# Group 0's tokens turned on TensorE, own engine orders for groups 0 and 1, and ScalarE's second conv half ahead of the squares

## The chip, the cores and the metric

One Trainium2 chip, one program on its 8 cores, each with its own 256 tokens and all the weights. The cores exchange nothing, so the time of a run is that of the slowest core, in device microseconds (us). Names: PE is TensorE, DVE is VectorE, ACT is ScalarE, POOL is GpSimd, SP is SyncE, which issues most loads.

## The reference

A decoder block over 2048 tokens of width 1024: RMSNorm, one input projection, two parallel mixers (mLSTM with a causal conv of width 4 on its queries and keys; gated linear attention, GLA), an output projection, cross-attention to 256 memory rows, a squared-ReLU MLP and a final norm. What matters here is the part ahead of a core's own tokens: both mixers carry a state through all earlier tokens.

```
q, k  = silu(causal_conv(h @ w_in[:, mq|mk]))            # mLSTM, 4 heads of 128
C_t   = f_t C_{t-1} + i_t k_t v_t^T ; n_t = f_t n_{t-1} + i_t k_t
S_t   = diag(a_t) S_{t-1} + k_t v_t^T                    # GLA, a = sigmoid(...)^(1/16)
```

All arithmetic is float32. A product is made of three passes of a split in two parts: hi*hi, lo*hi and hi*lo (`three`).

## The kernel before

Each core walks through the tokens before its own in seven groups of 256 (`g` = 0 to 6; `G_OWN` = 7 is its own), with zeros ahead of the first token. For a group it makes the mLSTM keys (`key_product`, two halves K01 and K23, 48 matmuls of 260 columns each), the GLA keys (`gla_key_product`, 48 of 256), the gates (`gate_product`, 16) and the decays z (`decay_product`), all from the transposed tokens `xt_hi`/`xt_lo`. The keys get the conv (`conv_in`, `conv_start` on ACT, `conv_taps` on DVE), a sigmoid (`conv_sigmoid` on ACT, `gated` on POOL), are turned (`turn_keys`) and multiplied with the normalised token rows (`sums`): G0 and G1 are the GLA sums, H0 to H3 the heads' sums, n the key sums, 12 matmuls of 512 columns for each G or H. DVE adds each to the carried sum in `px` (`add_gla`, `add_head`, `add_keys`).

Nothing plans the order: each engine has its program written out by hand, and semaphores tie them. PSUM is four pairs of banks, and `USES` lists who gets which pair in turn: `may_fill` makes PE wait until the pair's previous holder has been read. So `H2` of a group waits until DVE has read `G1`, and `H3` until it has read `G0`. PE runs in the order rbc (row scales spread over partitions), gates, cols (`turn_weights`), K01, then for g >= 2: turns, GLA keys, z, K23, sums of the group before. On DVE a group g >= 2 is: `rbc_out`, `split_rows`, `gate_rows` (gate sums and the row scans), `conv_in` and taps of half 0, decays, `conv_in` and `conv_taps` of half 1, then the additions with `next_scale` among them. On ACT `rows_squares(g + 1)` (squares of the next group's rows, for its norm) stands ahead of `conv_start` of half 1, on which `conv_taps` of half 1 waits.

At the start SP loads, in turn, a 260 KB slice of the transposed tokens (`xt_first`, 256 rows of 1040 bytes) and a 512 KB slice of the key weights (`wk`, 256 rows of 2 KB), four times; then the 1 MB of token rows (`tok`), the small constants, the gate weights (`wg`), the GLA key weights (`wgk`), rows 1 (`xr`), and group 1's transposed tokens, whose `raw` slots come free as `wgk` is split. ACT makes the hi part of each slice and DVE the lo part, and PE does all of the first column block over the eight row blocks before the next, so only the first 24 of 96 matmuls follow the loads.

Of the kernel before, what the change touches and what calls it, by code (L numbers as in the profile page):

```python
# [18 lines left out]
F32 = mybir.dt.float32  # L19
# [96 lines left out]
USES = []  # L116
USES += [("K010", 3, 1), ("K230", 2, 1), ("rbc0", 0, 1), ("gates0", 1, 1), ("gk0", 0, 1), ("z0", 3, 1)]
for _g in range(1, G_OWN + 1):

    _o = _g - 1  # L120
    USES += [(f"rbc{_g}", 2, 1), (f"gates{_g}", 1, 1), (f"cols{_o}", 2, 1), (f"K01{_g}", 3, 1)]
    if _g < G_OWN:
        if _g == 1:
            USES += [(f"gk{_g}", 0, 1), (f"z{_g}", 1, 1), (f"K23{_g}", 2, 1), (f"gkT{_o}", 3, 2), (f"KT{_o}", 1, 2)]
        else:
            USES += [(f"gkT{_o}", 2, 2), (f"KT{_o}", 0, 2), (f"gk{_g}", 1, 1), (f"z{_g}", 3, 1), (f"K23{_g}", 2, 1)]
# [4 lines left out]
    USES += [(f"G0{_o}", 2 if _g == 1 else 0, 1), (f"G1{_o}", 0 if _g == 1 else 1, 1),  # L131
             (f"H0{_o}", _a, 1), (f"H1{_o}", _b, 1), (f"H2{_o}", 1, 1), (f"H3{_o}", 0, 1), (f"n{_o}", _a, 1)]
# [25 lines left out]
def program(nc, A, out):  # L158
    ctx = ExitStack()
    with ctx:  # L160
# [19 lines left out]
        pad = sb("pad", [HEADS, 2, OWN])  # L180
        raw = sb("raw", [P, PAIRS, 2, COLS])
# [50 lines left out]
        ktw = sb("ktw", [P, TILES, COLS], F32, early)  # L232
        px = sb("px", [P, 2 + HEADS, D], F32, early)
        wg = sb("wg", [P, KT, G_ROWS], F32R, early)
        early.close()
        wg_raw = px[:, 0, 0:KT * G_PART].rearrange("p (k n) -> p k n", k=KT)
        xt_first = px[:, 2:5, :].rearrange("p a n -> p (a n)")[:, 0:KT * WIDE].rearrange("p (k n) -> p k n", k=KT)
# [78 lines left out]

        wg_in, gain_in, wg_zero, gates_added = (
            sem(n) for n in ("wg_in", "gain_in", "wg_zero", "gates_added"))
        rows_in = [sem(f"rows_in{k}") for k in range(2)]
        xt_first_in = [sem(f"xt_first_in{k}") for k in range(KT // 2)]  # L320
# [34 lines left out]

        def raw_pair_free(eng, n):

            if n < STREAM:
                kind, g, k = EARLY_PAIRS[n]
                if kind == "xt":  # L360
                    eng.wait_ge(xt_lo_ready, KT // 2 * g + k + 1)
                else:
                    eng.wait_ge(pre_lo, (KT if kind == "wgk" else 0) + 2 * k + 2)
# [35 lines left out]
        def _(sp):  # L399
# [77 lines left out]
        def _(pool):  # L477
# [6 lines left out]

            link(nc.gpsimd.memset(wa2[:], 0.0))
            nc.gpsimd.memset(wg_raw, 0.0).then_inc(wg_zero, 1)
            link(nc.gpsimd.memset(ident[:], 0.0))
            select(ident[:], [[-1, P]], 0, 1, 1.0, ALU.not_equal)
# [12 lines left out]
            def level_masks(levels):  # L501
                tmp = px[:, 5, 0:P]
# [16 lines left out]
            level_masks(range(0, 4))  # L519
# [14 lines left out]
            for g in range(G_OWN):  # L534
# [9 lines left out]
                if g == 0:  # L544
                    level_masks(range(4, LEVELS - 1))
# [57 lines left out]
        def _(act):  # L603
# [29 lines left out]
            def xt_high(g):  # L633
                for k in range(KT // 2):
                    n = EARLY_AT["xt", g, k]
                    raw_loaded(act, n)
                    if g and k == 0:
                        filled(act, f"K23{g - 1}" if g > 1 else "gk0")
                    run(xt_hi[:, 2 * k:2 * k + 2, :], raw[:, n % PAIRS, :, 0:WIDE], ACT.Copy).then_inc(xt_hi_ready, 1)

            def rows_squares(g):
                act.wait_ge(rows_in[g % 2], 16 * (g // 2 + 1))
# [40 lines left out]
            logs_and_exps()  # L683
            for k in range(KT // 2):
                act.wait_ge(xt_first_in[k], 16)
                two = slice(2 * k, 2 * k + 2)
                run(xt_hi[:, two, :], xt_first[:, two, :], ACT.Copy).then_inc(xt_hi_ready, 1)
                if k == 0:
                    act.wait_ge(gain_in, 16)
# [28 lines left out]
            for g in range(G_OWN):  # L718
                def weights():

                    act.wait_ge(row_max, g + 1)
                    if g:
                        filled(act, f"cols{g - 1}")
                    run(rows[:, R_W, :], rows[:, R_AA, :], ACT.Exp, bias=small4[:, S_NP:S_NP + 1])
                    run(small4[:, S_DEC:S_DEC + 1], small4[:, S_M:S_M + 1], ACT.Exp,
                        bias=small4[:, S_NP:S_NP + 1]).then_inc(row_exp, 1)

                if g:
                    if g == 1:
                        row_logs(g)  # L730
                        split_rows(g - 1)
                        weights()
                        decay_logs(g)
                    else:
                        split_rows(g - 1)
                        row_logs(g)
                    split_gla_keys(g - 1)
                    filled(act, f"KT{g - 1}", 2)
                    conv_start(f"K01{g}", 0, kc, HEADS)
                    split_keys(g - 1)  # L740
                else:
                    rows_squares(g + 1)
                    guess(("group", g + 1))
                    row_logs(g)
                    conv_start(f"K01{g}", 0, kc, HEADS)
                    conv_start(f"K23{g}", 1, kc, HEADS)
                    xt_high(g + 1)
                if g != 1:
                    weights()
                    decay_logs(g)  # L750
# [4 lines left out]
                if g:  # L755
                    rows_squares(g + 1)
                    conv_start(f"K23{g}", 1, kc, HEADS)
                    xt_high(g + 1)
# [4 lines left out]
                if g:  # L763
                    guess(("group", g + 1))
# [250 lines left out]
        def _(dve):  # L1015
# [49 lines left out]
            def gate_rows(g):  # L1065
# [9 lines left out]
                if g:  # L1075
                    weights_out(g - 1)
                else:
                    conv_in(f"K01{g}", g, 0)
                    conv_in(f"K23{g}", g, 1)
# [83 lines left out]
            for k in range(KT // 2):  # L1163
                dve.wait_ge(xt_hi_ready, k + 1)
                two = slice(2 * k, 2 * k + 2)
                tt(xt_lo[:, two, :], xt_first[:, two, :], xt_hi[:, two, :].bitcast(F32), ALU.subtract)\
                    .then_inc(xt_lo_ready, 1)
# [36 lines left out]
            def weigh_keys(g):  # L1204
                use = f"gkT{g}"
                for i in range(TILES):
                    dve.wait_ge(gt_hi_ready, TILES * g + i + 1)
                    tt(gt_lo[:, i, :], bank(use)[:, i, 0:256], gt_hi[:, i, :].bitcast(F32), ALU.subtract)\
                        .then_inc(free_of(use), 1)
                use = f"KT{g}"  # L1210
# [11 lines left out]
            def xt_low(g):  # L1222
                for k in range(KT // 2):
# [3 lines left out]
                    tt(xt_lo[:, two, :], raw[:, n % PAIRS, :, 0:WIDE], xt_hi[:, two, :].bitcast(F32), ALU.subtract)\  # L1227
                        .then_inc(xt_lo_ready, 1)
# [857 lines left out]
```

## Time and profile before

| | |
|---|---|
| Median of 3 runs | 793.07 us (788.52, 793.07, 880.7) |
| Profiled execution: span of the slowest core (core 3) | 785.6 us |
| Spans of the eight cores | 777.6 to 785.6 us |
| Busy: PE, DVE, ACT, POOL | 738.2, 562.7, 423.2, 145.5 us |
| TensorE's mean granted clock, core 3 | 0.983 |

The span runs from the first to the last instruction of a core. The profiled execution's own time has no row apart from it; the shortest run stands 2.9 us over the span and the median 7.5 us. In the timelines the first column is the start, the second how long the group of instructions took, and the brackets hold the engine's idle time before it and what ended that.

### The profile page before, as it was taken

Reading aid. Unit: us, or ns where it says so; the run is one execution under the profiler, and the core shown is the slowest. Engines: PE = TensorE matmul, PEld = TensorE weight load, DVE = VectorE, ACT = ScalarE, POOL = GpSimd, SP = SyncE. Lnnn points to the kernel's source line nnn. Section 1 sums busy time; section 2 is a strip of 40 time slices with the busy share of each in tenths; the row PEclk is TensorE's granted clock in tenths of the full one; section 3 lists DMA queues with packets and bytes.
Section 4 is the critical chain, followed back from the end, with each engine's and each line's share of the span. In section 5 each row is a group of like instructions: output and inputs, shape, how many; then the busy total and the mean of one; then the engine's idle time right before and its main releaser. Section 6 shows DMA issues by size and latency. Waiting matters only on the chain.

```text
span 785.6 us, 12446 instructions; the slowest of 8 cores (777.6 to 785.6 us)
## 1 busy us (share of the span) xinstructions
PE 738.2 (94%) x4946; PEld 671.4 (85%) x4946; DVE 562.7 (72%) x943; ACT 423.2 (54%) x758; POOL 145.5 (19%) x184
## 2 busy tenths in 40 slices
PE   1787799999999999999999999999999999999996
PEld 1777599898979797989988889899888999999985
DVE  2589877878788787898546878776757766665564
ACT  2665535354443545455645466565755865555552
POOL 5003604123241414064280001010000000000000
PEclk9999799999999999999997999999999999999999
DMA  8831211602021210425333533647445555566641
GB/s 130 229 83 54 54 55 13 97 1 79 31 55 55 55 55 1 161 57 160 107 108 109 160 108 109 194 147 221 137 142 180 176 184 190 185 205 190 188 158 54
DMA packets 53658, 91.88 MB, mean 117 GB/s; under 512 B 7424, under 2 KB 16736, under 8 KB 53472
## 3 DMA queue, kind: packets, MB, share of 16 engines
q1 hardware_dynamic: 53168, 89.51, 39.2%
q0 software_dynamic: 288, 1.57, 0.6%
q8 instruction: 39, 0.64, 0.3%
q14 instruction: 19, 0.16, 0.1%
q10 hardware_dynamic: 144, 0.00, 0.0%
HBM read 90.02 MB, written 1.05 MB: 116 GB/s over the span
## 4 chain that ended last, share of the span: by engine, by line
PE 57%; DVE 1%; ACT 0%; issue 0%; DVEq 0%
PE pair L1595 17%; PE pair L1596 17%; PE pair L1597 17%; PE pair L1878 1%; PE pair L1802 1%; PE pair L1817 1%; PE pair L1865 0%; PE pair L1892 0%; PE pair L1953 0%; PE pair L1896 0%; PE pair L1934 0%; PE pair L1933 0%; ACT rows L607 0%; PE pair L1910 0%; PE pair L1676 0%; PE pair L1948 0%
## 5 line engine op out<-in xcount | busy, mean ns | idle before, releaser
L1282 DVE SCALAR_TENSOR_TENSOR w_lo<-raw,gains,w_hi 128x512 fp32r<-128x512 f32 x176 | 132.9, 788 | 49.6 <-ACT w_hi L607 49.3
L607 ACT ACTIVATE w_hi<-raw,gains 128x512 fp32r<-128x512 f32 x176 | 121.2, 718 | 64.5 <-PE pair L1597 61.0
L1595 PE MATMUL pair<-xt_hi,w_hi 128*128 128x256 f32 (+1 forms) x384 | 108.1, 282 | 0.1
L1596 PE MATMUL pair<-xt_lo,w_hi 128*128 128x256 f32 (+1 forms) x384 | 107.9, 281 | 0.0
L1597 PE MATMUL pair<-xt_hi,w_lo 128*128 128x256 f32 (+1 forms) x384 | 107.7, 281 | 0.0
L1595 PE MATMUL pair<-xt_hi,wk_hi 128*128 128x260 f32 x256 | 77.1, 301 | 21.2 <-DVE wk_lo L1042 20.7
L1117 DVE SCALAR_TENSOR_TENSOR kc<-u,conv_w,kc 128x256 f32<-128x256 f32 x96 | 78.2, 849 | 17.7 <-ACT kc L607 16.5
L1280 DVE TENSOR_TENSOR w_lo<-raw,w_hi 128x512 fp32r<-128x512 f32 x80 | 54.9, 692 | 48.8 <-ACT w_hi L607 48.8
L607 ACT ACTIVATE w_hi<-raw 128x512 fp32r<-128x512 f32 x80 | 50.3, 631 | 55.0 <-PE pair L1597 55.0
L1597 PE MATMUL pair<-xt_hi,wk_lo 128*128 128x260 f32 x256 | 74.6, 291 | 0.0
L1596 PE MATMUL pair<-xt_lo,wk_hi 128*128 128x260 f32 x256 | 74.5, 291 | 0.0
L1595 PEld LDWEIGHTS pair<-xt_hi,w_hi 128*128 128x128 f32 x384 | 72.3, 188 | 0.7 <-issue 0.2
L1596 PEld LDWEIGHTS pair<-xt_lo,w_hi 128*128 128x128 f32 x384 | 72.3, 188 | 0.2
L1597 PEld LDWEIGHTS pair<-xt_hi,w_lo 128*128 128x128 f32 x384 | 72.4, 188 | 0.0
L1595 PEld LDWEIGHTS pair<-xt_hi,wk_hi 128*128 128x128 f32 x256 | 50.1, 196 | 22.6 <-DVE wk_lo L1042 21.6
L1595 PE MATMUL pair<-xn_hi,kt_hi 128*128 128x512 f32 x112 | 45.1, 402 | 11.1 <-DVE px L1159 7.8
L1596 PEld LDWEIGHTS pair<-xt_lo,wk_hi 128*128 128x128 f32 x256 | 50.3, 196 | 0.2
L1597 PEld LDWEIGHTS pair<-xt_hi,wk_lo 128*128 128x128 f32 x256 | 50.3, 197 | 0.0
L1595 PE MATMUL pair<-w_hi,hid_hi 128*128 128x512 f32 x128 | 49.8, 389 | 0.0
L1596 PE MATMUL pair<-w_lo,hid_hi 128*128 128x512 f32 x128 | 49.8, 389 | 0.0
L1597 PE MATMUL pair<-w_hi,hid_lo 128*128 128x512 f32 x128 | 49.8, 389 | 0.0
L1596 PE MATMUL pair<-xn_lo,kt_hi 128*128 128x512 f32 x112 | 44.3, 395 | 0.0
(332 smaller groups left out, 1908.7 us busy)
## 6 DMA issues: line engine op xcount, KB each, us to landing
raw<-in_w SPq DMA_DIRECT2D x64, 512.0 KB, 4.8
raw<-in_w_in SPq DMA_DIRECT2D x28, 512.0 KB, 4.9
raw<-in_xt SPq DMA_DIRECT2D x28, 260.0 KB, 3.7
tok<-in_xrows SPq DMA_DIRECT2D x4, 1024.0 KB, 4.9
xr<-in_xrows SPq DMA_DIRECT2D x4, 1024.0 KB, 4.9
raw<-in_wk_x SPq DMA_DIRECT2D x8, 512.0 KB, 4.4
raw<-in_w_out SPq DMA_DIRECT2D x8, 512.0 KB, 4.2
raw<-in_wq_x SPq DMA_DIRECT2D x8, 512.0 KB, 3.9
```

Of the source, the lines that this page charges most:

```text
L607: return nc.scalar.activation(to, src, func, **kw)
L1117: ins = stt(out=to[:, i, :], in0=u[:, i, 1 + j:1 + j + OWN], scalar=conv_w[:, j, kt0 + i:kt0 + i + 1], in1=to[:, i, :], op0=ALU.mult, op1= ...
L1280: ins = tt(w_lo[:, n % RING, :], src, hi, ALU.subtract)
L1282: ins = stt(out=w_lo[:, n % RING, :], in0=src, scalar=gains[:, gain, kt:kt + 1], in1=hi, op0=ALU.mult, op1=ALU.subtract)
L1595: mm(dst, left_hi, right_hi, start=start, stop=False, skip_group_check=True)
L1596: mm(dst, left_hi, right_lo, start=False, stop=False, skip_group_check=True)
L1597: return mm(dst, left_lo, right_hi, start=False, stop=stop, skip_group_check=True)
L1802: ins = transpose(bank(use)[:, t // 2, (t % 2) * OWN + i * P:(t % 2) * OWN + (i + 1) * P], src[:, i, kt * P:(kt + 1) * P], ident[:])
L1817: ins = transpose(both(use)[:, k * P:(k + 1) * P], px[:, j, kt * P:(kt + 1) * P], ident[:])
L1878: ins = mm(dst, z, z, start=True, stop=True)
```

## The change

Five things are done, no arithmetic is left out.

1. Group 0 has no transposed load. Its token rows come first, in two column halves, each followed by a slice of `wk`; TensorE turns them (16 turns of 128x128 into `XFa` and `XFb`), and ACT and DVE split from PSUM. The halo is set to zero. The separate `tok` load goes.
2. `first_keys` runs over row blocks outermost, with both halves (K01 and K23) in each, so all 96 matmuls follow the loads.
3. Groups 0 and 1 have own orders on PE, ACT and DVE. Group 1's transposed tokens get own buffers (`xt1_hi`, `xt1_lo`), are split before group 0's gates, and are loaded ahead of `xr`.
4. For g >= 2 ACT does `conv_start` of half 1 and `xt_high` ahead of `rows_squares`.
5. POOL's level masks move from the start to groups 2 to 5.

```diff
+USES = [("XFa", 0, 2), ("XFb", 1, 2), ("K010", 3, 1), ("K230", 2, 1), ("rbc0", 0, 1), ("gates0", 1, 1),
+        ("gk0", 0, 1), ("z0", 3, 1), ("K011", 1, 1), ("gk1", 2, 1), ("rbc1", 0, 1), ("gates1", 3, 1), ("cols0", 0, 1),
+        ("K231", 3, 1), ("gkT0", 0, 2), ("KT0", 1, 2), ("z1", 0, 1), ("G00", 2, 1), ("G10", 3, 1), ("H00", 1, 1),
+        ("H10", 2, 1), ("H20", 1, 1), ("H30", 0, 1), ("n0", 3, 1)]
...
-            for k in range(KT // 2):
-                two = slice(2 * k, 2 * k + 2)
-                sp.dma_start(xt_first[:, two, :], A["xt"][:, two, 0:WIDE]).then_inc(xt_first_in[k], 16)
+            for half in range(2):
+                cut = slice(half * COLS, (half + 1) * COLS)
+                sp.dma_start(tok[:, :, cut], A["xrows"][0:OWN, cut].rearrange("(i p) n -> p i n", p=P))\
+                    .then_inc(half_rows_in[half], 16)
+                load_pair(half)
+            for k in range(2, KT // 2):
                 load_pair(k)
-            load_rows(0)
             load_pad(0)
...
-                if kind == "xt" and k == 0 and g == 1:
-                    load_rows(g)
                 load_pair(n)
                 if kind == "xt" and k == KT // 2 - 1:
-                    if g >= 2:
-                        load_rows(g)
+                    load_rows(g)
                     load_pad(g)
... ScalarE
+            xt_high(1)
+            row_logs(0)
+            conv_start("K010", 0, kc, HEADS)
+            conv_start("K230", 1, kc, HEADS)
+            weights(0)
+            decay_logs(0)
+            rows_squares(1)
+            guess(("group", 1))
+            decay_exps(0)
+            split_rows(0)
+            key_sigmoids(0)
+            split_gla_keys(0)
+            row_logs(1)
...
+            for g in range(2, G_OWN):
...
+                decay_exps(g)
+                conv_start(f"K23{g}", 1, kc, HEADS)
+                xt_high(g + 1)
+                rows_squares(g + 1)
+                key_sigmoids(g)
+                guess(("group", g + 1))
... VectorE
             rbc_out(0)
-            next_scale(1)
-            gate_rows(0)
+            xt_low(1)
+            gate_sums(0)
+            conv_in("K010", 0, 0)
+            conv_in("K230", 0, 1)
+            gate_scans(0)
             new_maximum(0)
             decay_mins(0)
-            xt_low(1)
             gla_key("gk0", 1, 0)
             next_maximum(0)
+            next_scale(1)
+            decay_sums(0)
             rbc_out(1)
-            decay_sums(0)
             conv_taps(0, 0, kc, HEADS)
+            gate_sums(1)
+            weights_out(0)
             conv_taps(0, 1, kc, HEADS)
+            conv_in("K011", 1, 0)
+            low_gla_keys(0)
+            split_rows(0)
+            conv_in("K231", 1, 1)
+            weigh_keys(0)
+            gla_key("gk1", 1, 1)
+            gate_scans(1)
+            new_maximum(1)
+            decay_mins(1)
+            next_maximum(1)
+            add_gla(0, 0)
+            conv_taps(1, 0, kc, HEADS)
+            decay_sums(1)
+            add_gla(1, 0)
+            add_head(0, 0)
+            conv_taps(1, 1, kc, HEADS)
+            add_head(1, 0)
+            next_scale(2)
+            for h in range(2, HEADS):
+                add_head(h, 0)
+            add_keys(0)
... TensorE
+            def first_keys():
...
+                for kt in range(KT):
+                    pe.wait_ge(pre_lo, kt + 1)
+                    xt_split(pe, 0, kt // 2)
+                    for m in range(2):
+                        use = f"K{2 * m}{2 * m + 1}0"
+                        for i in range(2):
+                            here = slice((2 * m + i) * P, (2 * m + i + 1) * P)
+                            ins = three(bank(use)[:, i, 0:WIDE], wk_hi[:, kt, here], wk_lo[:, kt, here],
+                                        xt_hi[:, kt, :], xt_lo[:, kt, :], kt == 0, kt == KT - 1)
...
+            first_transposes()
+            first_keys()
...
+            key_product("K011", 1, 0).then_inc(full_of("K011"), 1)
+            gla_key_product(1)
+            spread("rbc1", TILES * 2)
+            gate_product(1)
+            turn_weights(0)
+            turn_gla_keys(0)
+            key_product("K231", 1, 1).then_inc(full_of("K231"), 1)
+            turn_keys(0)
+            decay_product(1)
+            sums(0)
```

## Rows read from the trace of the kernel before

**Rows 1.** The page: the span, and busy time by engine.

```profile
span 785.6 us, 12446 instructions; the slowest of 8 cores (777.6 to 785.6 us)
PE 738.2 (94%) x4946; PEld 671.4 (85%) x4946; DVE 562.7 (72%) x943; ACT 423.2 (54%) x758; POOL 145.5 (19%) x184
```

**Rows 2.** PE's waits over the span: total us, times, longest.

```profile
PE pair L1595 <- DVE wk_lo L1042: 20.7, 4, 10.4
PE pair L1595 <- DVE px L1159: 7.8, 5, 1.6
```

**Rows 3.** ScalarE's timeline at the start, core 3.

```profile
18.27 0.64 ACT L607 ACTIVATE xt_hi<-px 128x520 fp32r<-128x520 f32 x1 [2.34 <-DMA px<-in_xt]
...
24.22 1.33 ACT L607 ACTIVATE wk_hi<-raw,gains 128x512 fp32r<-128x512 f32 x2 [0.76 <-DMA raw<-in_w_in]
26.83 1.06 ACT L607 ACTIVATE sg<-tok 128x1024 f32<-128x1024 f32 x1 [1.28 <-DMA tok<-in_xrows]
```

**Rows 4.** By stretch: PE, PEld, DVE, ACT, POOL busy, clock, DMA share, GB/s. Core 0, then 3.

```profile
0.00:10.00 10.00, 1.38 (x6) 1.38 (x6) 2.80 (x4) 4.40 (x6) 7.83 (x28) 1.00 0.79 213
...
0.00:10.00 10.00, 0.00 (x0) 0.00 (x0) 1.18 (x2) 3.10 (x4) 7.57 (x32) 1.00 0.78 110
```

**Rows 5.** TensorE's timeline at group 2's start.

```profile
104.83 0.69 PE L1604 MATMUL pair<-diag,ones 128*128 128x128 f32 x4
```

**Rows 6.** VectorE's timeline through groups 0 and 1.

```profile
33.91 3.25 DVE L1042 SCALAR_TENSOR_TENSOR wgk_lo<-raw,gains,wgk_hi 128x256 fp32r<-128x256 f32 x8
...
40.65 0.17 DVE L1023 TENSOR_SCALAR var<-ss 128x2 f32<-128x2 f32 x1 [1.52 <-ACT ktw L607]
...
42.31 0.42 DVE L1068 TENSOR_TENSOR gT<-pair,rbc 128x256 f32<-128x256 f32 x1
...
63.13 1.94 DVE L1072 TENSOR_TENSOR gates<-gT 4x256 f32<-4x256 f32 x2
...
84.79 7.26 DVE L1117 SCALAR_TENSOR_TENSOR kc<-u,conv_w,kc 128x256 f32<-128x256 f32 x6 [0.64 <-ACT kc L607]
```

**Rows 7.** DMA issues of the page: size in KB, median us from issue to landing.

```profile
raw<-in_xt SPq DMA_DIRECT2D x28, 260.0 KB, 3.7
```

**Rows 8.** From 42.3 to 105.1 us: the stretch, DVE's waits, its xt_lo group.

```profile
42.30:105.10 62.80, 51.07 (x311) 45.10 (x310) 54.81 (x96) 33.21 (x63) 21.70 (x26) 0.92 0.20 52
...
DVE px L1157 <- PE pair L1597: 3.8, 3, 1.5
DVE rows L1085 <- ACT rows L607: 1.4, 2, 1.1
DVE kc L1117 <- ACT kc L607: 0.6, 1, 0.6
...
DVE nst L1191 <- PE pair L1676: 0.5, 1, 0.5
...
L1227 DVE TENSOR_TENSOR xt_lo<-raw,xt_hi 128x520 fp32r<-128x520 f32 x4 | 2.5, 680 | 0.0
```

**Rows 9.** ScalarE's table load after the sigmoids; VectorE's wait for the decay logs.

```profile
63.45 1.28 ACT L610 ACT_TABLE_LOAD   x1
...
125.81 0.69 DVE L1140 TENSOR_TENSOR decay<-zmin,decay 128x512 f32<-128x512 f32 x1 [2.18 <-ACT decay L607]
```

**Rows 10.** Group 2, one of five alike: ScalarE, VectorE, TensorE.

```profile
128.96 1.04 ACT L607 ACTIVATE sg<-xr 128x1024 f32<-128x1024 f32 x1
...
131.04 1.08 ACT L607 ACTIVATE kc<-u,conv_b,conv_w 128x256 f32<-128x256 f32 x2
...
131.66 5.86 DVE L1117 SCALAR_TENSOR_TENSOR kc<-u,conv_w,kc 128x256 f32<-128x256 f32 x6 [3.04 <-ACT kc L607]
137.44 2.46 DVE L1159 SCALAR_TENSOR_TENSOR px<-px,edec,pair 128x1024 f32<-128x1024 f32 x2
...
139.96 0.50 PE L1595 MATMUL pair<-xn_hi,kt_hi 128*128 128x512 f32 x1 [1.60 <-DVE px L1159]
```

**Rows 11.** One more stretch of core 3, columns as in rows 4.

```profile
78.00:83.00 5.00, 5.00 (x12) 3.72 (x12) 4.93 (x7) 3.05 (x6) 2.73 (x2) 0.50 0.08 33
```

More of the change, by code:

```diff
@@ L180, in program @@
         pad = sb("pad", [HEADS, 2, OWN])
+        level = sb("level", [P, P])
         raw = sb("raw", [P, PAIRS, 2, COLS])
@@ L319, in program @@
         rows_in = [sem(f"rows_in{k}") for k in range(2)]
-        xt_first_in = [sem(f"xt_first_in{k}") for k in range(KT // 2)]
+        half_rows_in = [sem(f"half_rows_in{k}") for k in range(2)]
+        halo_zero = sem("halo_zero")
         block = ctx.enter_context(nc.Block())
@@ L501, in level_masks @@
             def level_masks(levels):
-                tmp = px[:, 5, 0:P]
+                tmp = level[:]
                 for lv in levels:
@@ L636, in xt_high @@
                     raw_loaded(act, n)
-                    if g and k == 0:
-                        filled(act, f"K23{g - 1}" if g > 1 else "gk0")
-                    run(xt_hi[:, 2 * k:2 * k + 2, :], raw[:, n % PAIRS, :, 0:WIDE], ACT.Copy).then_inc(xt_hi_ready, 1)
+                    if g > 1 and k == 0:
+                        filled(act, f"K23{g - 1}" if g > 2 else "gk0")
+                    run(xt_of(g)[0][:, 2 * k:2 * k + 2, :], raw[:, n % PAIRS, :, 0:WIDE], ACT.Copy)\
+                        .then_inc(xt_hi_ready, 1)
             def rows_squares(g):
-                act.wait_ge(rows_in[g % 2], 16 * (g // 2 + 1))
+                if g:
+                    act.wait_ge(rows_in[g % 2], 16 * (g // 2 + g % 2))
                 if g > 1:
@@ L683, in _ @@
             logs_and_exps()
+            act.wait_ge(gain_in, 16)
             for k in range(KT // 2):
[L685 to L689, printed above, removed]
+                use = ("XFa", "XFb")[k // 2]
+                filled(act, use, k % 2 + 1)
+                run(xt_hi[:, 2 * k:2 * k + 2, HALO:], by_tiles(bank(use)[:, k % 2, :]), ACT.Copy)\
+                    .then_inc(xt_hi_ready, 1)
                 early_high("wk", wk_hi, range(k, k + 1))
@@ L716, in split_keys, with weights, decay_exps @@
                     run(kt_hi[:, i, :], ktw[:, i, :], ACT.Copy).then_inc(kt_hi_ready, 1)
[L718 to L726, printed above, removed]
-                if g:
[L729 to L750, printed above, removed]
+            def weights(g):
+                act.wait_ge(row_max, g + 1)
+                if g:
+                    filled(act, f"cols{g - 1}")
+                run(rows[:, R_W, :], rows[:, R_AA, :], ACT.Exp, bias=small4[:, S_NP:S_NP + 1])
+                run(small4[:, S_DEC:S_DEC + 1], small4[:, S_M:S_M + 1], ACT.Exp,
+                    bias=small4[:, S_NP:S_NP + 1]).then_inc(row_exp, 1)
+            def decay_exps(g):
                 act.wait_ge(gla_in, g + 1)
@@ L762, in _ @@
                 logs_and_exps()
-                if g:
-                    guess(("group", g + 1))
+            xt_high(1)
[11 more added lines that the diff above has]
+            row_logs(1)
+            filled(act, "KT0", 2)
+            conv_start("K011", 0, kc, HEADS)
+            split_keys(0)
+            weights(1)
+            decay_logs(1)
+            conv_start("K231", 1, kc, HEADS)
+            decay_exps(1)
+            xt_high(2)
+            rows_squares(2)
+            guess(("group", 2))
+            key_sigmoids(1)
+            for g in range(2, G_OWN):
+                split_rows(g - 1)
+                row_logs(g)
+                split_gla_keys(g - 1)
+                filled(act, f"KT{g - 1}", 2)
+                conv_start(f"K01{g}", 0, kc, HEADS)
+                split_keys(g - 1)
+                weights(g)
+                decay_logs(g)
+                decay_exps(g)
[4 more added lines that the diff above has]
+                guess(("group", g + 1))
             def high(n):
@@ L1074, in gate_rows, with gate_scans @@
                 ins.then_inc(gates_added, 1)
[L1075 to L1079, printed above, removed]
+            def gate_scans(g):
                 dve.wait_ge(gates_added, g + 1)
@@ L1299, in _ @@
             split_rows(g - 1)
-            gate_rows(g)
+            gate_sums(g)
+            weights_out(g - 1)
+            gate_scans(g)
             link(ts(rows[:, R_M, :], rows[:, R_M, :], small4[:, S_M:S_M + 1], None, ALU.max))
@@ L1306, in _ @@
             decay_mins(g)
+            low_gla_keys(g - 1)
             weigh_keys(g - 1)
@@ L1706, in turn_keys @@
                     ins.then_inc(full_of(use), 1)
-            for m in range(2):
-                use = ("K010", "K230")[m]
-                key_product(use, 0, m).then_inc(full_of(use), 1)
+            first_transposes()
+            first_keys()
             pe.wait_ge(const_made, 1)
@@ L1717, in _ @@
             decay_product(0)
-            for g in range(1, G_OWN + 1):
+            key_product("K011", 1, 0).then_inc(full_of("K011"), 1)
[8 more added lines that the diff above has]
+            sums(0)
+            for g in range(2, G_OWN + 1):
                 spread(f"rbc{g}", TILES * (g + 1))
```

144 lines of the change are left out of this document (81 added, 63 removed).

## The prediction

> **What bounds the kernel now.** I read the page first: PE is busy for 738.2 of 785.6 us [rows 1], so some 47 us of idle time are all that a new order can give back, apart from the clock. PE's waits say where it lies [rows 2]: 20.7 us in four waits for the key weights' lo parts at the start, and 7.8 us in five waits of at most 1.6 us for DVE's additions, one in each of groups 2 to 6. So the change works on a start and on a seam that recurs. Group 2's first instruction on PE starts at 104.83 us [rows 5]; from there the groups are alike.
>
> The start hangs on loads. The last slice of `wk` lands at 24.22 us on core 3, and ScalarE then waits another 1.28 us for the token rows [rows 3]. I call this landing L. In the first 10 us core 0 gets 213 GB/s and core 3 only 110, with its DMA engines busy for 0.78 of the time [rows 4]: the queues are full and something shared is short. The slowest core is such a starved one, so I work on core 3.
>
> From group 0's gate product in DVE's program (42.31 us, [rows 6]) to group 2's start at 105.1 us it is DVE that sets the pace: 54.81 us busy of 62.80, against PE's 51.07 [rows 8]. There PE waits for DVE more than DVE for PE.
>
> **Part 1, the loads.** Ahead of L stand eight loads of 256 rows each: four of 1040-byte rows, four of 2 KB. After the change six loads of 256 2-KB rows: 3.1 MB in both cases, but 1536 row pieces for 2048. Loading began at about 2 us, so L stands 22.2 us behind it. If pieces set the price, that becomes 16.7 and L = 18.7; if bytes do, L stays at 24.2. Two things speak for the pieces' side: the 1 MB `tok` load, which the neighbouring cores' queues carry now before core 3 is served, goes as well; and `tok` lands only 2.6 us after `wk` [rows 3], far more bytes in a us than the mixture before it. I take L = 19.5, a gain of 4.7, with 0 and 7 as ends. The 16 turns and group 0's splits stand between loads on engines that idle there (PE is busy for nothing in core 3's first 10 us), so they cost nothing as long as PE waits for weights. That cover does not shrink to zero even if L comes at 17. `first_keys` lets 24 matmuls follow each slice and leaves 24 instead of 72 behind the last; this shortens PE's start, but PE isn't what comes next: the gates wait for ACT and DVE.
>
> The row shows that two cores that load at once get 213 and 110. By the Trainium skill (HBM Reference, the table at its head) two cores share about 716 GB/s, some 358 each; by that rule six loads would take 9 us and L would be near 11. The trace does not agree with that here: the two together get 323.
>
> **Part 2, from L to group 0's gates.** Before: 42.31 - 24.22 = 18.1 us. After: `wgk_lo` ended at 33.91 + 3.25 = 37.16, which is L + 12.9 [rows 6]; the 1.28 us wait for `tok` goes, so L + 11.6. The small constants and the gate weights are issued by SP behind fewer large loads, so they move with L. Group 1's token slices take the slots that `wgk_lo` frees, now ahead of `xr`, and DVE splits them before it reads the gates: 3.7 us to land [rows 7], 0.64 on ACT [rows 3], 0.68 on DVE [rows 8]: L + 16.6. Gain 1.5. What stands behind this wait on DVE is everything; PE needs z0 next and idles about 1 us. In exchange PE's old wait for these slices goes.
>
> **Part 3, DVE from the gates to group 2.** Before 62.8 us. Leaves: the xt_lo split, 2.5 [rows 8]; waits for PE's sums, 3.8, since PE now has the sums ready when DVE comes; the wait for the row logs 1.1 of 1.4, those for kc 0.6 and nst 0.5 [rows 8]; and 1.1 of the 1.94 us of the gate sums [rows 6], which ran beside POOL's masks (two such adds should take about as long as twice gT, 0.42 each). Comes: `next_scale(1)`, from 40.65 to 42.31, 1.7 [rows 6]; a wait for `rows_squares(1)`: the wait for the decay logs was 2.18 [rows 9], the squares add 2.08 behind them (131.04 - 128.96, [rows 10]), DVE's `gla_key` of about 0.7 stands in between, so 3.6; a wait in `low_gla_keys(0)`: ACT must finish a sigmoid (about 0.6), load the table, 1.28 [rows 9], and copy (about 0.3) while DVE has 0.7 of `conv_in`, so 1.5. Taps of group 1's second half stay beside POOL's xt split, as at 84.79 [rows 6]. Sum: 62.8 - 2.5 - 3.8 - 1.1 - 0.6 - 0.5 - 1.1 + 1.7 + 3.6 + 1.5 = 60.0. Gain 2.8. Group 2 starts for DVE at 19.5 + 16.6 + 60.0 = 96.1 instead of 105.1: **9.0 us**.
>
> PE is covered in this stretch. It waits for `weights_out(0)` before it may turn the GLA keys (cols0 and gkT0 share a pair), about 4 us; for `xn_lo`; and longest before H20, whose pair is freed by `add_head(0, 0)`, behind the first taps: by the same durations some 5 us. All of that is idle time that DVE's chain hides. Its price is the clock. After the two waits around 75 us the granted clock was 0.50 from 78 to 83 us, that is 1.2 GHz, and 12 matmuls of 512 columns took 5 us there [rows 11], some 2.5 us more than at full clock. The Trainium skill (TensorE: Matmul & The Clock Gate, Part 1) says likewise that idle time drops the engine to the lower level, and (Part 4) that turns do not count as work; by this rule the new gaps are cold each time. I add nothing, because DVE is behind PE by 2 to 3 us at the end of the stretch, and keep 0 to 4 us as the range.
>
> **Part 4, groups 2 to 6.** The conv's second half moves ahead of the squares on ACT: 2.08 us earlier [rows 10]. DVE waited 3.04 us for it, so its taps and the two GLA additions come 2.08 earlier; G1 is read at 139.90 - 2.08 = 137.8, while PE is ready for H2 at 139.96 - 1.60 = 138.4. The wait goes, with 0.5 us to spare. What is late next is the squares: ACT's sigmoids follow them about 1 us behind the taps' end, where ACT idled anyway, and `guess` answers DVE later in the additions. POOL's masks now run there, beside additions that wait for PE at their end. In group 2 both before and after are set by DVE, so the whole 2.1 counts; in groups 3 to 6, four times 1.55: 6.2. **8.3 us**, ends 2 and 8.3.
>
> From group 7 on PE is busy without a break and no step changes: 0.
>
> **Sum.** 9.0 + 8.3 = 17.3 us, span 768.3. The runs stood 2.9 to 7.5 us over the span of the profiled execution (788.52 shortest, 793.07 median), so 771.2 to 775.8; I say **773.5**.
>
> **The rivals.**
>
> *Bytes, not pieces, set the start.* L stays at 24.2. For it: queues already full at 110 GB/s. Against it: how fast `tok` came. The gain is 12.6, time 778.5 (from 788.52: 775.9, from 793.07: 780.5). Chance 0.25.
>
> *The seam only moves.* ACT's later squares, sigmoids and guess, or POOL's masks beside DVE's additions, push `next_scale` so far that rbc of the next group waits, and part 4 gives only the 2.1: gain 11.1, time 780. Against it: ACT is idle for over 3 us there now. Chance 0.1.
>
> *More than that at the start.* L = 17 and DVE's waits smaller than I make them: gain 21 to 23, time 768. Chance 0.15.
>
> *Slower: PE goes cold and stays so.* Place: group 0's and 1's sums, between waits of 4 and 5 us. Price by the stretch at 0.50 [rows 11]: 2.5 us for each 5 us of work. Behind the first long wait PE has about half of its 51.07 us of work [rows 8] (an estimate); all of it cold costs 13, of which 3 are hidden. That takes the start's 9.0 and leaves 7 of the total. It ends slower only if the lower clock reaches into the dense groups after it for another 15 us of work or more; there the trace shows nothing but full clock (0.92 on average in the gappy stretch, [rows 8]). Time from 790 on. Chance 0.04.
>
> **The numbers.** My forecast 0.46, the rivals 0.25, 0.1, 0.15 and 0.04. Range 764 to 783: the low end is the better start from the shortest run's offset, the high end is bytes and half of a lost seam from the median's. About 2% (16 us) is what a measurement of this kernel can tell from no change, and the forecast lies right behind that line: of 0.46 some 0.38 are beyond it, with the better start's 0.15 and a little of the first rival 0.57; within 2% 0.40; slower 0.03.
>
> **What would show it.** Right: ScalarE's last `wk_hi` at 19 to 20 us on core 3; group 2's first PE instruction at 93 to 95 and DVE's at about 96; DVE waiting 3 to 4 us for squares at about 46 and PE 4 to 5 us before H20; no wait of PE for px in groups 3 to 6. Wrong: last slice after 22 us; px waits that stay; a granted clock of 0.5 outside groups 0 and 1; or a new slowest core whose start didn't move.

## The result: no gain, and a little slower

The changed kernel takes 795.18 us (median of 10 runs, 793.78 the shortest), the kernel before 791.63 (10 runs beside it). The ratio is 1.006, with a 95% interval from 1.0043 to 1.0078; it leaves out two of the changed kernel's runs (819.13 and 874.7) and one of the kernel before (880.7), in which the cores of one die ran at a lower clock. The forecast was 773.5 us, range 764 to 783: wrong in sign and outside the range.

Page of the changed kernel (profiled on core 3): span, and TensorE's (PE's) busy time.

```profile
span 793.6 us, 12485 instructions; the slowest of 8 cores (787.0 to 793.6 us)
PE 748.3 (94%) x4962; PEld 680.5 (86%) x4962; DVE 573.5 (72%) x943; ACT 422.6 (53%) x758; POOL 143.4 (18%) x186
```

PE is busy 10.1 us longer than in [rows 1], with 16 instructions more. Sixteen turns don't take 10 us: the same matmuls ran slower. Its waits (total us, times, longest), changed kernel:

```profile
PE pair L1651 <- DVE px L1189: 10.7, 5, 2.3
PE pair L1736 <- DVE u L1139: 10.4, 1, 10.4
PE pair L1696 <- DMA tok<-in_xrows: 8.2, 2, 5.2
PE pair L1651 <- DVE px L1187: 3.3, 1, 3.3
PE pair L1785 <- DVE cols L1095: 2.3, 1, 2.3
```

Of the waits in [rows 2], the 20.7 us for weights are gone, but 8.2 us for the token rows that PE now turns first and one wait of 10.4 stand in their place, and the five at the seam between groups, which were to vanish, grew from 7.8 to 10.7 us.

**Where the time went.** The first instruction of groups 2, 3 and 7 on PE, core 3, was at 104.8, 147.2 and 316.8 us before ([rows 5] has the first) and is at 99.6, 146.5 and 324.5 after. So group 2 starts 5.2 us earlier (forecast 9.0); group 2 takes 46.9 us for 42.4, that is +4.5; groups 3 to 6 take 44.5 for 42.4 each, +8.4 in all (for groups 2 to 6 the forecast was -8.3); and from group 7 to the end it is 469.1 us for 468.8, +0.3. Sum: +8.0, as the spans say (793.6 - 785.6).

**The start.** Changed kernel, core 3, timeline of SP, ScalarE (ACT), VectorE (DVE) and PE, each line with its start and its duration:

```profile
15.14 1.33 ACT L625 ACTIVATE wk_hi<-raw,gains 128x512 fp32r<-128x512 f32 x2
...
24.21 2.83 SPq L440 DMA_DIRECT2D raw<-in_xt  x4
27.09 1.92 SPq L419 DMA_DIRECT2D xr<-in_xrows  x1
...
23.31 3.25 DVE L1075 SCALAR_TENSOR_TENSOR wgk_lo<-raw,gains,wgk_hi 128x256 fp32r<-128x256 f32 x8
...
29.61 0.64 ACT L625 ACTIVATE xt_hi<-raw 128x520 fp32r<-128x520 f32 x1 [4.31 <-DMA raw<-in_xt]
...
40.37 0.64 ACT L625 ACTIVATE xt_hi<-raw 128x520 fp32r<-128x520 f32 x1 [2.35 <-DMA raw<-in_xt]
...
41.66 0.42 DVE L1101 TENSOR_TENSOR gT<-pair,rbc 128x256 f32<-128x256 f32 x1
...
53.22 0.17 DVE L1056 TENSOR_SCALAR var<-ss 128x2 f32<-128x2 f32 x1 [3.65 <-ACT ktw L625]
...
101.71 1.22 DVE L1086 COPY rbc<-rbc 128x4 f32<-128x4 f32 x1
```

The weights come early: L, the landing of the last `wk`, is 15.14 us, where [rows 3] had 24.22. `wgk_lo` ends at 26.56, L + 11.4. Then the chain stops: group 1's four token slices, issued from 24.21 to 27.04, arrive one by one until 40.37, each after ScalarE has idled for it. DVE therefore reads group 0's gates at 41.66 and not at 31.7, and that is PE's wait of 10.4 us. By stretch (us; busy time of PE, PEld, DVE, ACT, POOL; clock, DMA share, GB/s), core 3: first the kernel before, 15 us long, where the loads are another mixture, then the changed one (its row of the first 10 us answers to [rows 4]):

```profile
27.00:42.00 15.00, 15.00 (x110) 15.00 (x109) 7.13 (x28) 10.58 (x28) 0.00 (x0) 1.00 0.88 217
```

```profile
0.00:10.00 10.00, 1.94 (x8) 1.57 (x8) 2.02 (x3) 3.69 (x5) 3.60 (x18) 1.00 0.74 197
...
27.00:33.00 6.00, 6.00 (x53) 6.00 (x53) 0.70 (x1) 0.64 (x1) 0.00 (x0) 1.00 0.98 124
```

In the first 10 us core 3 is no longer starved (197 GB/s, core 0 gets 198). While group 1's slices load, the queues are full (0.98 of the time) and yet move 124 GB/s.

**The seam.** The seam is the place in a group where PE, about to start H2 of the group before, waits for DVE's additions. Group 3 of the changed kernel, one of four alike: GpSimd (POOL), DVE, PE.

```profile
170.78 1.29 POOL L557 TENSOR_TENSOR gk<-gk,ekw 128x512 f32<-128x512 f32 x1 [8.66 <-ACT edec L625]
172.29 5.70 POOL L516 TENSOR_TENSOR xt_lo<-raw,xt_hi 128x520 fp32r<-128x520 f32 x4 [0.22 <-ACT xt_hi L625]
...
171.23 8.47 DVE L1147 SCALAR_TENSOR_TENSOR kc<-u,conv_w,kc 128x256 f32<-128x256 f32 x6 [0.96 <-ACT kc L625]
179.63 2.46 DVE L1189 SCALAR_TENSOR_TENSOR px<-px,edec,pair 128x1024 f32<-128x1024 f32 x2
...
182.14 0.50 PE L1651 MATMUL pair<-xn_hi,kt_hi 128*128 128x512 f32 x1 [2.10 <-DVE px L1189]
```

DVE's wait for the second half of `kc` fell from 3.04 us [rows 10] to 0.96, the 2.08 of the forecast to a hundredth. But the six taps take 8.47 us instead of 5.86. One tap in the two kernels (least, median, greatest in ns), first before, then after:

```profile
L1117 DVE SCALAR_TENSOR_TENSOR kc<-u,conv_w,kc x6: 483/950/1539, 131.7 to 136.0; 128x256 f32<-128x256 f32 x6
```

```profile
L1147 DVE SCALAR_TENSOR_TENSOR kc<-u,conv_w,kc x6: 1124/1468/1610, 171.2 to 178.2; 128x256 f32<-128x256 f32 x6
```

The same instruction on the same shape takes 0.48 us or 1.5. The short ones are the first three of before, which start ahead of GpSimd's split; all the long ones stand beside a GpSimd product or split. PE then waits 2.10 us where it had waited 1.60, and its clock gives way. PE's H2 and H3 behind the wait, kernel before, then changed (columns as above):

```profile
139.90:146.00 6.10, 6.04 (x29) 5.08 (x30) 4.91 (x11) 0.41 (x2) 1.27 (x2) 1.00 0.97 97
```

```profile
182.00:190.00 8.00, 7.86 (x31) 6.46 (x32) 5.37 (x11) 0.41 (x2) 2.76 (x11) 0.79 0.08 19
```

Their 24 matmuls take 7.35 us instead of 5.74. So the 2.1 us that a group lost are 0.5 of wait and 1.6 of clock. Core 0 shows the two apart: PE waits 2.06 us in both of these groups (4 and 5), and in the second the clock stays full.

```profile
185.51:230.02 44.51, 42.45 (x274) 38.55 (x274) 36.04 (x57) 20.03 (x37) 14.02 (x15) 0.96 0.30 49
230.02:272.92 42.90, 40.84 (x275) 37.36 (x274) 36.27 (x57) 20.03 (x37) 16.52 (x21) 1.00 0.18 50
```

Of the 32 groups 3 to 6 on the eight cores, 28 take 44.4 to 44.6 us at a mean clock of 0.96 and four take 42.9 at 1.00. The wait alone costs 0.5 us, and the clock behind it falls nearly always, not always.

### The profile page after: what moved, and what is told of

Same layout as the page of the kernel before. It is cut to its first block, busy times and chain, and to the rows that moved or that the text cites. A ratio compares the mean times of both kernels' runs of the same rounds, so it can differ in the third digit from the quotient of the medians.

```text
span 793.6 us, 12485 instructions; the slowest of 8 cores (787.0 to 793.6 us)
## 1 busy us (share of the span) xinstructions
PE 748.3 (94%) x4962; PEld 680.5 (86%) x4962; DVE 573.5 (72%) x943; ACT 422.6 (53%) x758; POOL 143.4 (18%) x186
## 4 chain that ended last, share of the span: by engine, by line
PE 57%; DVE 1%; ACT 0%; issue 0%; DVEq 0%
PE pair L1651 17%; PE pair L1652 17%; PE pair L1653 17%; PE pair L1972 1%; PE pair L1896 1%; PE pair L1911 1%; PE pair L1959 0%; PE pair L1986 0%; PE pair L2047 0%; PE pair L1990 0%; PE pair L2028 0%; PE pair L2027 0%; ACT rows L625 0%; PE pair L2004 0%; PE pair L1764 0%; PE pair L2042 0%
## 5 line engine op out<-in xcount | busy, mean ns | idle before, releaser
L1147 DVE SCALAR_TENSOR_TENSOR kc<-u,conv_w,kc 128x256 f32<-128x256 f32 x96 | 87.4, 949 | 6.7 <-ACT kc L625 5.5
L1651 PE MATMUL pair<-xn_hi,kt_hi 128*128 128x512 f32 x112 | 48.2, 431 | 13.9 <-DVE px L1189 10.7
L1652 PE MATMUL pair<-xn_lo,kt_hi 128*128 128x512 f32 x112 | 47.5, 424 | 0.0
```

What stands on the lines that cost most here:

```text
L1147: ins = stt(out=to[:, i, :], in0=u[:, i, 1 + j:1 + j + OWN], scalar=conv_w[:, j, kt0 + i:kt0 + i + 1], in1=to[:, i, :], op0=ALU.mult, op1= ...
L1651: mm(dst, left_hi, right_hi, start=start, stop=False, skip_group_check=True)
L1652: mm(dst, left_hi, right_lo, start=False, stop=False, skip_group_check=True)
```

## The experiments

Three theories had to be told apart. **F**: the pieces of 1040 bytes, loaded by all cores at once, set when group 1's slices land. **G**: GpSimd's work beside DVE's taps sets the seam. **H**, the prediction's: the place of the squares on ScalarE sets it. The first runs test which part of the change costs what. The expectations were written before the theories had these letters: "theory A" there is G here, and e5's "rival G" and e6's "rival H" are others, explained where they stand.

**e1_squares_back**: the changed kernel with ScalarE's old order in groups 2 to 6.

```diff
                 decay_exps(g)
+                rows_squares(g + 1)
                 conv_start(f"K23{g}", 1, kc, HEADS)
                 xt_high(g + 1)
-                rows_squares(g + 1)
```

> The changed kernel with one part undone: for groups 2 to 6 ScalarE does the squares ahead of the conv's second half again. Theory A (VectorE's taps run at a third of their speed while GpSimd splits xt, 1.5 us against 0.48, and the new order makes all six of them fall beside that split): six taps take about 5.9 us again instead of 8.5, PE's wait before H2 is 1.6 instead of 2.1 us, the 24 matmuls of H2 and H3 take 5.7 instead of 7.35 us, a group lasts 42.4 instead of 44.5 us, and the kernel ends 10 to 13 us earlier: 781 to 785 us, ratio to before 0.988 to 0.994. Rival B (GpSimd's masks or the load of xt make the groups long, not the order on ScalarE): groups stay at 44.5 us, 794 us.

Measured: 786.53 us, ratio 0.9942 (0.9925 to 0.996). DVE's taps in group 3, and group 3 by stretch, core 3:

```profile
171.83 5.87 DVE L1147 SCALAR_TENSOR_TENSOR kc<-u,conv_w,kc 128x256 f32<-128x256 f32 x6 [3.04 <-ACT kc L625]
```

```profile
145.00:187.40 42.40, 40.87 (x274) 37.39 (x274) 33.60 (x57) 20.02 (x37) 15.42 (x21) 1.00 0.23 51
```

The 42.4 us are back, to the tenth, though GpSimd's masks still stand in these groups. So the loss at the seam comes from ScalarE's order alone, and the masks cost nothing. The new start and the new orders of groups 0 and 1 are worth 0.6%.

**e2_half_first_alone**: the kernel before with that one move and nothing else.

```diff
                 if g > 1:
+                    conv_start(f"K23{g}", 1, kc, HEADS)
+                    xt_high(g + 1)
+                    rows_squares(g + 1)
-                    rows_squares(g + 1)
-                    conv_start(f"K23{g}", 1, kc, HEADS)
-                    xt_high(g + 1)
```

> The kernel before with one part of the change alone: for groups 2 to 6 ScalarE does the conv's second half and xt's hi part ahead of the squares. Theory A (taps beside GpSimd's xt split): six taps take 8.5 instead of 5.9 us, PE's wait before H2 grows from 1.6 to 2.1 us and the clock falls behind it, five groups of 44.5 us, so 10 to 13 us slower than before: 801 to 804 us, ratio 1.013 to 1.017. Rival C (as the prediction had it: taps start 2.1 us earlier and last as long, PE's waits go): 8 us faster, 783 us.

Measured: 802.08 us, ratio 1.0144 (1.0105 to 1.0183). Group 3 on the profiled core 5:

```profile
153.10:197.60 44.50, 42.41 (x273) 38.43 (x274) 36.06 (x57) 20.03 (x37) 12.54 (x9) 0.96 0.16 49
```

44.5 us as in the changed kernel, with nothing else changed (over the eight cores, 34 of the 40 groups 2 to 6 are so, six take 42.9). Part 4, forecast at -8.3 us, costs some 11.

**e3_pool_split_last**: the changed kernel; GpSimd splits the next group's tokens behind its key products.

```diff
-                if g:
+                if g == 1:
                     xt_low(g + 1)
                 gated(g, kc, k_ready)
+                if g > 1:
+                    xt_low(g + 1)
```

> The changed kernel, with GpSimd's xt split moved behind the multiplication by the sigmoids in groups 2 to 6, so that it no longer runs beside the taps. Theory A: six taps take 3 to 4.5 us (the first one or two stand beside GpSimd's gk product), PE has no wait before H2, H2 and H3 take 5.7 us, a group lasts 40.8 us; five groups save 3.7 us each: 775 to 779 us, ratio 0.979 to 0.985. Rival D (the split then comes too late, or the additions are slowed by it as the taps were): PE waits for xt_lo ahead of the gates or for px, and the time stays above 785 us.

Measured: 784.92 us, ratio 0.9911 (0.9884 to 0.9938). Core 0, group 2: GpSimd's work and DVE's row scale, and then the taps' durations (least, median, greatest):

```profile
125.27 1.30 POOL L557 TENSOR_TENSOR gk<-gk,ekw 128x512 f32<-128x512 f32 x1 [8.66 <-ACT edec L627]
...
132.58 1.14 DVE L1058 TENSOR_SCALAR var<-ss 128x2 f32<-128x2 f32 x1
...
134.88 5.09 POOL L516 TENSOR_TENSOR xt_lo<-raw,xt_hi 128x520 fp32r<-128x520 f32 x4
```

```profile
L1149 DVE SCALAR_TENSOR_TENSOR kc<-u,conv_w,kc x6: 473/482/1129, 125.7 to 128.6; 128x256 f32<-128x256 f32 x6
```

Only the first tap, beside `gk`, is slow (1.13 us); the others take 0.48, and PE waits for `px` no longer ahead of H2. That is theory G, on the chip. The time is still 6 us above the 775 to 779 expected. GpSimd's product and split now stand beside `next_scale`, three of whose four instructions on two columns go from about 0.16 to 1.1 or 1.2 us. PE therefore waits at the head of a group instead: on core 0 three times before the rbc product, up to 0.81 us, and three times before the gates, up to 0.5. The groups take 41.2 to 44.2 us, the longer ones at less than full clock. The Trainium skill states the rule (SBUF — State Buffer, the section on the two separate sides): VectorE and GpSimd share a pair of ports as "an exclusive lock, not a bandwidth split", taken for a whole instruction by whoever starts first, by VectorE with two SBUF inputs against a GpSimd op that reads SBUF. The trace agrees: the taps read `u` and `kc` from SBUF and go from 0.48 to 1.5 us, about the length of one GpSimd split (1.27 to 1.43); the `px` additions with one PSUM input keep their 1.27. `var` and `diag` of `next_scale`, which read one SBUF tensor and at most a column of scalars, were slowed as well (1.14 and 1.34 us), so in this trace two SBUF inputs are not the only case.

**e4_rows1_late**: group 1's token rows (`xr`, 1 MB) are loaded behind its slices. Its expectation calls e3 the base; it was built on the changed kernel itself, so its seam is the changed kernel's and only the start is to be read.

```diff
                 if kind == "xt" and k == KT // 2 - 1:
+                    if g == 1:
+                        sp.wait_ge(xt_lo_ready, KT // 2)
                     load_rows(g)
```

> The kernel with GpSimd's split behind the sigmoids (e3), and the 1 MB load of rows 1 held back until group 1's xt is split. Theory E (group 1's xt slices land late, at 30 to 41 us, because the row load stands in the same queues right behind them): slices land by 33 us, group 0's gates start near 34 instead of 42 us. Rival F (the slices of 1040-byte rows are slow by themselves when all cores load them at once): they still land one each 3 to 4 us, up to 40 us, and rows 1 now lands later, at about 47.

Measured, in a single run: 790.48 us. The last slice, core 3:

```profile
36.16 0.64 ACT L627 ACTIVATE xt_hi<-raw 128x520 fp32r<-128x520 f32 x1 [0.15 <-DMA raw<-in_xt]
```

4.2 us earlier than after the change. On the mean of the cores group 0's gates come at 36.0 us for 39.3, group 2 at 93.4 for 96.9. The other profiled runs whose start is the changed kernel's (e1, e3, e6, e9) have means from 38.6 to 40.7 for the gates, so 36.0 lies outside their spread. It is between the two expectations: the rows behind cost 3.3 us, and the slices stay slow without them.

**e5_rows_2080**: e3, with the token slices laid out so that a row piece has 2080 bytes, not 1040 twice (`raw_xt(n)` is the slot seen as two rows of 260 that follow each other). The array in device memory is laid out anew by group for this, so the pieces' addresses change too, and with them the spacing (8320 bytes for 8208).

```diff
-                    src, dst = A["xt"][:, 2 * k:2 * k + 2, g * OWN:g * OWN + WIDE], slot[:, :, 0:WIDE]
+                    src, dst = A["xt"][g, :, 2 * k:2 * k + 2, :], raw_xt(n)
```

> The same kernel (e3) with the transposed tokens laid out by group in device memory, so that a slice is 128 runs of 2080 bytes, 8320 bytes apart, instead of 256 of 1040 bytes, 8208 apart. Theory F (piece size and layout of these rows cost it): group 1's four slices land within 8 us of their issue, by 33 us, DVE's first gate operation moves from 42 to 34 us, and the kernel ends 5 to 8 us earlier than e3: 777 to 780 us, ratio 0.981 to 0.985. Rival G (bandwidth shared by the cores of a pair, whatever the layout): no change, 785 us.

Measured: 778.27 us, ratio 0.9842 (0.9814 to 0.9871). The last slice, and the stretch that in the changed kernel had 0.98 and 124, core 3:

```profile
34.10 0.64 ACT L631 ACTIVATE xt_hi<-raw 128x520 fp32r<-128x520 f32 x1 [0.92 <-DMA raw<-in_xt]
```

```profile
27.00:33.00 6.00, 5.29 (x45) 5.08 (x44) 2.74 (x6) 1.64 (x3) 0.00 (x0) 1.00 0.95 222
```

Through queues that are about as full, 222 GB/s instead of 124: in these 6 us 630 packets carry 1.33 MB where 666 carried 0.74. On the mean of the cores gates come at 34.3 us for e3's 39.2, group 2 at 91.5 for 96.8. The part of theory F on the pieces holds: at this place their number, more than their bytes, is the price. Two things are not told apart from it: the new addresses, and what all cores' loading at once adds.

**e6_split_behind_scale**: e3, with GpSimd's split behind `next_scale` and that one addition later.

```diff
                 if g > 1:
+                    pool.wait_ge(diag_ready, TILES * (g + 2))
                     xt_low(g + 1)
...
                 add_head(0, g - 1)
+                add_head(1, g - 1)
                 next_scale(g + 1)
-                for h in range(1, HEADS):
+                for h in range(2, HEADS):
```

> The same kernel (e3), with GpSimd's xt split waiting until DVE has made the next group's scales, and those made one addition later, so that no DVE operation with operands in SBUF stands beside a long GpSimd instruction. Theory A (DVE waits for or shares its SBUF port with GpSimd; operations that read PSUM don't): row scale and diagonals take 1.7 us instead of 7, PE waits neither for px nor for the diagonals in groups 2 to 6, a group lasts 40.8 us instead of 41.3 to 42.8, and the kernel is 5 to 8 us faster than e3: 777 to 780 us, ratio 0.981 to 0.985. Rival H: the additions, then beside the split, slow down instead, and nothing is gained.

Measured: 776.32 us, ratio 0.9804 (0.976 to 0.9847). Group 3 by stretch, core 3:

```profile
139.50:180.00 40.50, 40.50 (x274) 37.40 (x274) 31.73 (x57) 19.99 (x37) 14.92 (x16) 1.00 0.39 55
```

PE is busy 40.50 of 40.50 us at full clock: the seam is gone, and with this work on PE a group can't be shorter.

**e8_before_split_moved**: the kernel before with e6's two edits for its groups 2 to 6, ScalarE in the old order.

```diff
-                if g:
+                if g == 1:
                     xt_low(g + 1)
                 gated(g, kc, k_ready)
+                if g > 1:
+                    pool.wait_ge(diag_ready, TILES * (g + 2))
+                    xt_low(g + 1)
...
+                if g > 1:
+                    add_head(1, g - 1)
                 next_scale(g + 1)
-                for h in range(1, HEADS):
+                for h in range(2 if g > 1 else 1, HEADS):
```

> The kernel before, with nothing of the change; only in groups 2 to 6 GpSimd splits the next group's tokens behind next_scale's diagonals, and next_scale stands one head later. Theory G says that the wait for px in these groups was set by the last three taps, at 1.5 instead of 0.48 us beside GpSimd's split, and not by the place of the squares: with all six taps at 0.48 they end 3 us earlier, PE's 1.6 us waits go, the groups take 40.5 to 40.8 us instead of 42.4, total 781 to 784 us, ratio 0.988 to 0.993, although ScalarE still does the squares first. Rival H (the order on ScalarE is what binds, as the prediction had it): the wait of 3 us for the second half of kc stays and with it PE's wait; groups stay at 42 us and the time at 790.

Measured: 781.16 us, ratio 0.9875 (0.9837 to 0.9912). Core 3, DVE's taps of group 3, and group 3 by stretch:

```profile
165.10 2.81 DVE L1120 SCALAR_TENSOR_TENSOR kc<-u,conv_w,kc 128x256 f32<-128x256 f32 x6 [3.06 <-ACT kc L610]
```

```profile
137.90:178.40 40.50, 40.50 (x274) 37.39 (x274) 31.12 (x57) 19.98 (x37) 11.74 (x10) 1.00 0.19 53
```

DVE still waits 3.06 us for ScalarE, and the group takes 40.5 us all the same, since six taps take 2.81. That is G against H: what made PE wait was the taps' length.

**e9_squares_back_split_moved**: e6 with ScalarE's old order.

```diff
+                rows_squares(g + 1)
                 conv_start(f"K23{g}", 1, kc, HEADS)
                 xt_high(g + 1)
-                rows_squares(g + 1)
```

> The kernel of e6 with ScalarE's old order in groups 2 to 6 (squares ahead of the conv's second half). What is moving the second half worth once the split is out of its way? Theory G: nothing, since the taps have 1.4 us to spare even when they start 2.1 us later (before had them 3 us longer and PE waited 1.6); groups stay at 40.5 us and the ratio within 0.003 of e6's 0.980. Rival H: the prediction's 2.1 us a group were real and only hidden by the split; then e9 has waits for px again and groups of 41.5 to 42.6, ratio 0.987 to 0.993.

Measured: 776.02 us, ratio 0.9816 (0.9778 to 0.9854), e6's within either interval. Group 3, core 3:

```profile
139.40:179.90 40.50, 40.50 (x275) 37.39 (x274) 31.51 (x57) 19.92 (x37) 14.95 (x16) 1.00 0.23 55
```

With the split out of the way, moving the second half is worth nothing.

**e7_all_three**: the edits of e6, e5 and e4 together.

```diff
+                    src, dst = A["xt"][g, :, 2 * k:2 * k + 2, :], raw_xt(n)
...
+                    if g == 1:
+                        sp.wait_ge(xt_lo_ready, KT // 2)
                     load_rows(g)
...
+                    pool.wait_ge(diag_ready, TILES * (g + 2))
                     xt_low(g + 1)
```

> The kernel of e6 (the changed kernel, GpSimd splits a slice only behind next_scale's diagonals, next_scale one head later) with the token slices laid out as in e5 (pieces of 2080 bytes) and group 1's token rows behind its slices as in e4. Theory F (the size of the pieces sets how long group 1's slices take) and theory G (GpSimd's reads beside VectorE's taps cost the seam) are about different stretches, so their gains must add: e5 took 5.3 us off rbc2 against its own base, e4 3.5 off its base, e6 2.0 us off each of groups 2 to 6. I expect group 2 to start at 90 to 92 us on the mean of the cores, groups of 40.5 us from there, and 767 to 771 us, ratio 0.970 to 0.976. Rival: the two gains meet in the same limit (an earlier start only makes the dense groups wait for loads): then the time stays at e6's 776 and the start's gain shows up as new waits for raw slices in groups 2 and 3.

Measured: 765.89 us, ratio 0.9689 (0.966 to 0.9718): 3.1% faster than the kernel before, 24.7 us. It came out 1 us below the lower end expected; the two gains add. On the mean of the cores the gates come at 32.1 us and group 2 starts at 88.7, and PE has no wait for `px` from there. Core 3, group 2's first 5.8 us, the whole of group 2, and group 3:

```profile
89.20:95.00 5.80, 5.80 (x25) 5.42 (x26) 5.65 (x7) 4.64 (x6) 2.52 (x2) 0.50 0.01 3
...
89.20:133.90 44.70, 44.70 (x272) 41.36 (x272) 33.96 (x58) 22.33 (x41) 13.19 (x11) 0.90 0.09 31
133.90:174.50 40.60, 40.60 (x275) 37.50 (x274) 31.78 (x57) 19.98 (x37) 15.00 (x16) 1.00 0.17 54
```

Both groups keep PE busy throughout; the first takes 4.1 us more, because PE enters it at half its clock (0.50), straight from a wait of 2.1 us for the row scale's diagonals.

## Why the prediction was wrong, step by step

**Part 1, L.** Forecast 19.5, measured 15.14: right direction, too small by half (9.1 us of gain, not 4.7). I scaled core 3's old time by pieces, but in it core 3 was starved, with 110 GB/s to core 0's 213 [rows 4]; now the two get 197 and 198, and all eight cores have L between 14.6 and 16.0 us (before: 17.6 to 24.2). Before, every second core was starved: in the first 10 us cores 0, 2, 4 and 6 got 213 to 215 GB/s and 1, 3, 5 and 7 got 107 to 113 (cores 2 and 3 together 325). On the mean of all eight, L went from 21.1 to 15.3, a gain of 5.8, so the rest of core 3's 9.1 is the evening out. What evened the cores out I did not test.

**Part 2, L to the gates. This failed.** Forecast 16.6, measured 26.5 (41.66 - 15.14). The one wrong term is the landing of group 1's slices, put at 3.7 us by the median of 28 loads [rows 7]; from the end of `wgk_lo` to the last slice it took 13.8 (40.37 - 26.56). Four of the 28 loads are these, and a median does not see them. They are issued in 2.8 us, with 1 MB of rows behind them, and from the first issue to the last landing 16 us pass. All cores now reach L together and issue them at about the same time; what that adds is not tested. On the mean of the cores larger pieces, at their new addresses, gave back 4.9 us (e5), the rows behind the slices 3.3 (e4), and both 7.2 (e7), whose gates at 32.1 us come 16.4 behind its mean L of 15.7, as forecast. The other terms held: `wgk_lo` at L + 11.4 (11.6), and the splits.

**Part 3, the gates to group 2.** Forecast 60.0, measured 60.05 (101.71 - 41.66). The wait for the squares was 3.65 (3.6) and that in `low_gla_keys(0)` 1.8 (1.5). But the hit is luck. A wait of 2.5 for group 1's rbc sums had no place in my sum: DVE's idle time in the stretch grew by 2.5 us (7.99 to 10.48) where my terms let it shrink by 0.4, and its work shrank by 5.2 us (54.81 to 49.57) where my terms had 2.4. The two misses, of some 2.9 us each, cancel. PE's waits before it were smaller than forecast: 2.3 for cols (about 4), 3.3 before H20 (about 5). Together the start gave DVE 3.4 us and PE 5.2, not 9.0.

**Cold clock.** I kept 0 to 4 us for it and added nothing. It is real: on core 3 group 2 takes 46.9 us where groups 3 to 6 take 44.5, and 4.1 us more than its neighbour in e7, the top of that range; over the eight cores it is 0.7 to 3.1 us in the changed kernel and 0.5 to 4.2 in e7.

**Part 4, groups 2 to 6. This failed, in sign.** Forecast -8.3; alone in e2 it costs some 11 us. The wait went as computed. What I held fixed was the duration behind it: I moved the six taps 2.08 us earlier at 5.86 us [rows 10]. Part 3 did note that group 1's taps take 7.26 beside GpSimd's split [rows 6], and for the same shape 5.86 in [rows 10]; I used both numbers and never asked why they differ. Moving `xt_high` and the conv together pulled the split forward too: in both kernels it begins 1.06 us behind the first tap (132.72 and 131.66 before, 172.29 and 171.23 after). Before, three taps had started by then. Now `gk`'s product, which had ended before the taps, ran beside the first one; that tap took 1.12 us, and the other five all fell beside the split and the product behind it. The taps ended 0.5 us later than before, not 2.1 earlier, and behind a wait of 2.1 us PE lost its clock in nearly every group where behind 1.6 it had in none. Two of my own signs of being wrong came with this: `px` waits that stay, and a clock of 0.5 outside groups 0 and 1.

**Group 7 on.** Forecast 0, measured +0.3.

**The rivals.** The second rival, that the seam only moves, had the right place and the wrong partner: I feared the squares and the masks, not the taps' own length. The slower rival named the clock in groups 0 and 1; the clock did pay, but mostly at the seams. By the 2% line the result is no change, which had 0.40, but every case that I put there was a gain of over 1%; only the clock rival, 0.04, lay near or above the time before. A move that takes an engine's order and its neighbour's work along deserved more.

## What to carry to other kernels

When an edit moves an instruction, list what then runs beside it, and look whether the trace has the same instruction at two durations: 0.48 and 1.5 us in one group of six was the whole case at the seam, and the fix (GpSimd's splits where VectorE reads PSUM) gave 1.25% on the kernel before and 2.5% on the changed one (1.006 to 0.980). For a load that moves, take the landing time from a stretch with as many cores and queues busy as the new one, not from a median over the run. A critical chain whose wait you shorten is a gain only if the work behind the wait keeps its length.

## What the runs showed of the hardware

- A VectorE instruction with two SBUF inputs on 128x256 took 0.48 us alone and 1.1 to 1.6 beside a GpSimd elementwise instruction (the kernel before and the changed one); instructions on two columns went from 0.16 to 1.1 or 1.2 us (e3); additions with one PSUM input kept their 1.27 us.
- Behind a seam wait of 1.6 us PE's clock stayed full in all 40 groups of the kernel before (five groups, eight cores). Behind one of 2.06 to 2.12 us it fell in 28 of the 32 groups 3 to 6 of the changed kernel (on core 3, 0.79 over the 8 us behind it) and stayed full in four. In e3 it also fell where two shorter waits, 0.81 and 0.48 us, stood 1.2 us apart (core 0, 0.50 from 144 to 146 us), so the length of one wait does not decide it.
- On full queues, with the other cores loading alike, core 3 moved 124 GB/s (666 packets in 6 us, most of 1040 bytes) in the changed kernel and 222 (630 packets, most of 2080 bytes, some of 4096) in e5.
